# Layer normalization by column strips, and modulation rows of layer 1 summed in groups of four

### Which function is being tuned?

```
def _layer_norm(x, g, b):
    xf = x.astype(F32)
    mu = jnp.mean(xf, -1, keepdims=True)
    var = jnp.mean(jnp.square(xf - mu), -1, keepdims=True)
    return ((xf - mu) * lax.rsqrt(var + LN_EPS) * g.astype(F32) + b.astype(F32)).astype(x.dtype)
...
    for l in range(DEPTH):
        mod = (jax.nn.silu(cvec) @ P['w_ada'][l] + P['b_ada'][l])[:, None, :]
        sh1, sc1, g1, sh2, sc2, g2 = jnp.split(mod, 6, axis=-1)
        ctx = None if caches is None else tuple(t[:, l] for t in caches)
        mix, ctx_tensors = _token_mixer(x * (1.0 + sc1) + sh1, P, l, ctx)
        x = _layer_norm(DN_ALPHA * x + g1 * mix, P['ln1_g'][l], P['ln1_b'][l])
        h = x * (1.0 + sc2) + sh2
        f = _dense_ffn(h, P, l // 2) if l % 2 == 0 else _moe_ffn(h, P, l // 2)
        x = _layer_norm(DN_ALPHA * x + g2 * f, P['ln2_g'][l], P['ln2_b'][l])
```

### What was edited?

The normalization squares the sums as they are (not centered), and forms the variance as mean square minus squared mean. Mean and mean square are summed in four strips of 32 columns of TensorE, each strip with 64 of the 256 tokens, so that the result is one row per strip; the arithmetic of the variance, the root and the reciprocal act on 64 columns instead of 256, and two sets of four products (spread) copy the mean and the reciprocal root to all partitions. The sums of one chunk pair's values and of the pair before's squares alternate. The modulation tiles of layer 1 are summed with two products each onto one 32-row strip, four tiles to a group; ScalarE copies the four rows out, and a small set of products turns them into columns. All six groups lie in the dense stage. The first down product of each bank starts the accumulation, and the zero products are gone.

```diff
@@ -67,7 +67,7 @@
 LATE_SLOTS = 3
 LATE_START = [0, 1]
 LATE_OF_UNIT = [[t for t in range(3 * u + 2, 3 * u + 5) if t < ADA_TILES] for u in range(DENSE_UNITS)]
-LATE_FIRST, LATE_MID = 8, 16
+LATE_GROUPS = ADA_TILES // 4
 
 MIX = [FIRST + EARLY * (l == 0) + GATES + ["up_a0", "up_a1", "up_b", "up_c"] + [f"out{i}" for i in range(4)]
        for l in range(L)]
...
@@ -129,6 +129,7 @@
     add("iota8", np.broadcast_to(np.arange(8), (P, 8)))
     add("order8", np.broadcast_to(np.arange(8) - 8.0 * NE * TOK * (np.arange(8) == FIXED), (P, 8)))
     add("sooner", np.broadcast_to((np.arange(NSP)[None, :] < np.arange(NSP)[:, None]).reshape(-1), (P, NSP * NSP)))
+    add("lead4", t[:, None] == 32 * np.arange(4)[None])
     return np.concatenate(parts, 1)
 
 
...
@@ -276,11 +277,13 @@
         def gate_tile(l, i):
 
             if l == 1 and i == 4:
-                return shaped(zeros[:, :], (2, TOK))
+                return shaped(picks[:, :], (2, TOK))
             return early_gates[i] if i < 4 else sg[:, 2 * i - 8:2 * i - 6, :]
 
         cut = carver(work, WORK)
-        merged, mtmp, yLN, rstd = cut(KC, TOK), cut(KC, TOK), cut(KC, TOK), cut(TOK)
+        merged, mtmp, yLN = cut(KC, TOK), cut(KC, TOK), cut(KC, TOK)
+        lnmean, lnvar, msq = cut(H), cut(H), cut(H)
+        MEAN_BANK = [5, 5, 0, 5]
 
         cut = carver(wide, WIDE)
         late_w = [cut(KC, TW) for _ in range(LATE_SLOTS)]
...
@@ -1035,32 +1027,60 @@
                 pe.wait_ge(sem("up_read"), 2 * l + 2)
                 rows_outer(l, [f"out{i}" for i in range(4)], merged, 4, ready=4 * l)
 
-            def late_rows(t0, t1):
-
-                for t in range(t0, t1):
+            def late_rows(g):
+
+                for t in range(4 * g, 4 * g + 4):
                     pe.wait_ge(sem("late_used"), t + 1)
-                    cols = bank[3 if t < LATE_FIRST else 2][:, 4 * t:4 * t + 4].rearrange("p (h s) -> p h s", h=2)
+                    rows, total = slice(32 * (t % 4), 32 * (t % 4) + 32), shaped(late_sum[t], (2, TW))
                     for st in range(2):
-                        for h in range(2):
-                            for x in range(2):
-                                a = 256 * st + P * h + H * x
-                                last = mm(cols[HALVES[x], h, st:st + 1], late_sum[t][:, a:a + H], C("ones")[:, 0:1],
-                                          start=True, stop=True)
-                    if t + 1 in (LATE_FIRST, ADA_TILES):
-                        last.then_inc(sem("ada_turned"), 1)
+                        last = mm(bank[2][rows, 0:TW], picks[:, 32 * st:32 * st + 32], total[:, st, :],
+                                  start=(st == 0), stop=(st == 1))
+                last.then_inc(sem("late_sum"), 1)
+
+            def late_turn(g):
+
+                pe.wait_ge(sem("late_row"), g + 1)
+                cols = bank[3][:, 16 * g:16 * g + 16].rearrange("p (k h s) -> p h k s", k=4, h=2)
+                for h in range(2):
+                    for x in range(2):
+                        a = P * h + H * x
+                        last = mm(cols[HALVES[x], h], rowbuf[:, g % 2, a:a + H], C("rows8"), start=True, stop=True)
+                if g == LATE_GROUPS - 1:
+                    last.then_inc(sem("ada_turned"), 1)
 
             def layer_norm(n):
 
-                for b, src, ready, done in ((0, yLN, "ln_y", "ln_mean"), (1, mtmp, "ln_sq", "ln_var")):
-                    if n == 1 and b == 1:
-                        late_rows(LATE_MID, LATE_MID + 1)
-                    for m in range(KC):
-                        if m % 2 == 0:
-                            pe.wait_ge(sem(ready), 4 * n + m // 2 + 1)
-                        last = mm(bank[b][:, 0:TOK], C("mean_d"), src[:, m, :], start=(m == 0), stop=(m == KC - 1))
-                    last.then_inc(sem(done), 1)
-                if n == 1:
-                    late_rows(LATE_MID + 1, ADA_TILES)
+                def strips(out, src, m):
+
+                    for g in range(4):
+                        a = 32 * g
+                        last = mm(out[a:a + 32], C("mean_d")[:, a:a + 32], src[:, m, 2 * a:2 * a + H],
+                                  start=(m == 0), stop=(m == KC - 1), skip_group_check=True)
+                    return last
+
+                def spread(out, rows):
+
+                    for g in range(4):
+                        last = mm(out[:, H * g:H * g + H], C("lead4")[:, g:g + 1].to_broadcast([P, P]), rows,
+                                  start=True, stop=True)
+                    last.then_inc(sem("ln_spread"), 1)
+
+                for c in range(5):
+                    if c < 4:
+                        pe.wait_ge(sem("ln_y"), 4 * n + c + 1)
+                        for m in (2 * c, 2 * c + 1):
+                            last = strips(bank[0][:, TOK:TOK + H], yLN, m)
+                        if c == 3:
+                            last.then_inc(sem("ln_mean"), 1)
+                    if c > 0:
+                        pe.wait_ge(sem("ln_sq"), 4 * n + c)
+                        for m in (2 * c - 2, 2 * c - 1):
+                            last = strips(bank[1][:, 0:H], mtmp, m)
+                last.then_inc(sem("ln_var"), 1)
+                pe.wait_ge(sem("ln_mean_in"), n + 1)
+                spread(bank[MEAN_BANK[n]], lnmean)
+                pe.wait_ge(sem("ln_rstd"), n + 1)
+                spread(bank[1][:, TOK:2 * TOK], lnvar)
 
             def gate_up(par, k, h_from=None, between=None):
 
...
@@ -1078,27 +1098,24 @@
                         between()
                 last.then_inc(sem("dense_gu_used"), 1)
 
-            def down(par, k, hid_count, final=False, between=None):
+            def down(par, k, hid_count, first=False, final=False, between=None):
                 pe.wait_ge(sem(f"full{3 * par + 2}"), k * 16 + DENSE_FULL[3 * par + 2])
                 pe.wait_ge(sem("dense_hid"), hid_count)
                 if final:
-                    last_rows(lambda m: bk(4 + m // 2, 2, TOK)[:, m % 2, :], slot2(3 * par + 2), hid[par],
-                              between).then_inc(sem("dense_d_used"), 1)
+                    last_rows(lambda m: bk(4 + m // 2, 2, TOK)[:, m % 2, :], slot2(3 * par + 2),
+                              hid[par]).then_inc(sem("dense_d_used"), 1)
                     return
                 for c in range(2):
                     for m in range(KC):
                         last = mm(bk(4 + m // 2, 2, TOK)[:, m % 2, :], slot2(3 * par + 2)[:, c, P * m:P * m + P],
-                                  hid[par][:, c, :], start=False, stop=False, skip_group_check=True)
+                                  hid[par][:, c, :], start=(first and c == 0 and m % 2 == 0), stop=False,
+                                  skip_group_check=True)
                         if between and m % 3 == 2:
                             between()
                 last.then_inc(sem("dense_d_used"), 1)
 
             def dense_mixer():
 
-                pe.wait_ge(sem("ln_y"), 4)
-                for b in range(4):
-                    mm(bank[4 + b][:, :], zeros[:, 0:P], zeros[:, :], start=True, stop=False,
-                       skip_group_check=True)
                 gate_up(0, 1, h_from=4)
 
                 def turn(i):
...
@@ -1108,16 +1125,20 @@
                         if par == 0 or not isinstance(i, int):
                             pe.wait_ge(sem("dense_hid"), i * 2 + (0 if par else 1))
                         gate_up(par, i + (1 if par else 2))
-                        down(1 - par, i + 1, i * 2 + (1 if par else 2))
+                        down(1 - par, i + 1, i * 2 + (1 if par else 2), first=(par == 1 and isinstance(i, int)))
 
                 done = [0]
 
                 def next_late():
 
-                    if done[0] == 0:
+                    g = done[0]
+                    done[0] += 1
+                    if g == 0:
                         pe.wait_ge(sem("dense_hid"), DENSE_UNITS - 1)
-                    late_rows(done[0], done[0] + 1)
-                    done[0] += 1
+                    if 0 < g <= LATE_GROUPS:
+                        late_turn(g - 1)
+                    if g < LATE_GROUPS:
+                        late_rows(g)
 
                 turn(0)
                 with pe.Fori(1, DENSE_UNITS // 2 - 1) as i:
...
@@ -1129,9 +1150,8 @@
                 gate_up(0, k + 1, between=next_late)
                 next_late()
                 down(1, k, DENSE_UNITS - 1, between=next_late)
-                assert done[0] == LATE_FIRST
-                down(0, k + 1, DENSE_UNITS, final=True, between=next_late)
-                assert done[0] == LATE_MID
+                assert done[0] > LATE_GROUPS
+                down(0, k + 1, DENSE_UNITS, final=True)
 
             def expert_mixer():
 
...
@@ -1450,12 +1470,10 @@
             def layer_norm(n):
 
                 for c in range(4):
-                    act.wait_ge(sem("ln_centered"), 4 * n + c + 1)
+                    act.wait_ge(sem("ln_y"), 4 * n + c + 1)
```

(78 more changed lines are left out.)

### Where does the old version spend its time?

How to read it: one execution, slowest core, us unless ns; L and a number is a source line. 1 busy time by engine, 2 the same in 40 slices (tenths; PEclk the granted TensorE clock), 3 DMA queues, 4 the chain that set the end, 5 groups by cost and what they waited for, 6 DMA issues and landing times.

```text
span 1882.6 us, 35935 instructions
## 1 busy us (share of the span) xinstructions
PE 1791.2 (95%) x16134; PEld 1385.3 (74%) x16134; DVE 562.2 (30%) x1373; ACT 232.6 (12%) x495; POOL 11.7 (1%) x24
## 2 busy tenths in 40 slices
PE   6998899999999999989998999999999999989896
PEld 4876688878888788878887888766676666557653
DVE  1244531259991234444234200110011010001103
ACT  0121121020000123123103000000000000000002
POOL 0000000000000000000000000000000000000000
PEclk8999999999999999999998999999999999999999
DMA  9434433347863432301355999999999999999893
GB/s 386 160 112 156 179 119 136 134 181 309 325 257 154 155 108 101 112 29 64 115 222 207 362 420 419 420 421 420 421 420 421 421 420 420 420 421 420 340 421 144
DMA packets 73753, 511.77 MB, mean 272 GB/s; under 512 B 9346, under 2 KB 10818, under 8 KB 12036
## 3 DMA queue, kind: packets, MB, share of 16 engines
q1 hardware_dynamic: 72964, 508.88, 67.3%
q0 software_dynamic: 640, 0.66, 0.1%
HBM read 507.79 MB, written 1.70 MB: 271 GB/s over the span
## 4 chain that ended last, share of the span: by engine, by line
PE 56%; DMA 4%; DVE 1%; SPq 1%; ACT 0%; issue 0%; DVEq 0%; ACTq 0%
PE bank L637 15%; PE bank L1224 11%; PE bank L1216 7%; PE bank L1266 5%; PE bank L1238 5%; DMA area<-in_moe 4%; PE bank L1021 3%; PE bank L1249 2%; PE bank L1277 1%; PE bank L1060 1%; SPq L559 1%; PE bank L861 1%; PE bank L821 1%; PE bank L845 0%; PE bank L1231 0%
## 5 line engine op out<-in xcount | busy, mean ns | idle before, releaser
L637 PE MATMUL bank<-hT,area 128*128 128x256 f32 (+1 forms) x2080 | 463.1, 383 | 2.4 <-DVE hT L1696 2.1
L637 PEld LDWEIGHTS bank<-hT,area 128*128 128x128 f32 (+1 forms) x2080 | 393.1, 190 | 64.7 <-issue 7.0
L1224 PE MATMUL bank<-area,mixer 128*64 128x256 f32 x2240 | 252.4, 380 | 11.7 <-DMA area<-in_moe 10.5
L1691 DVE TENSOR_TENSOR hT<-hT,bank 128x256 f32<-128x256 f32 (+1 forms) x154 | 61.0, 396 | 610.9 <-ACT hT L1620 535.4
L1224 PEld LDWEIGHTS bank<-area,mixer 128*64 128x64 f32 x2240 | 163.4, 137 | 102.5 <-issue 33.3
L1216 PEld LDWEIGHTS bank<-mixer,area 128*64 128x64 f32 x3584 | 150.1, 137 | 18.0 <-issue 17.1
L1216 PE MATMUL bank<-mixer,area 128*64 128x96 f32 x3584 | 158.0, 247 | 0.6 <-ACT mixer L1609 0.6
L1266 PE MATMUL bank<-area,hT 128*64 128x512 f32 x560 | 126.9, 595 | 2.3 <-DMA area<-in_moe 2.3
L637 PEld LDWEIGHTS bank<-mixer,area 128*128 128x128 f32 x896 | 103.3, 192 | 6.3 <-issue 6.2
L637 PE MATMUL bank<-mixer,area 128*128 128x128 f32 x896 | 104.7, 275 | 0.0
L1238 PE MATMUL bank<-area,hT 128*128 128x512 f32 (+1 forms) x224 | 103.0, 603 | 0.0
(11 more groups left out here) (319 smaller groups left out, 1492.6 us busy)
## 6 DMA issues: line engine op xcount, KB each, us to landing
area<-in_moe SPq DMA_DIRECT2D x336, 1024.0 KB, 21.4
area<-in_mix SPq DMA_DIRECT2D x62, 1024.0 KB, 4.8
area<-in_ada SPq DMA_DIRECT2D x48, 1024.0 KB, 5.7
area<-in_dense SPq DMA_DIRECT2D x33, 1024.0 KB, 7.0
cst<-in_cst SPq DMA_DIRECT2D x1, 2235.5 KB, 19.7
xT<-in_xT SPq DMA_DIRECT2D x1, 1024.0 KB, 16.4
out_yT<-xT SPq DMA_DIRECT2D x4, 256.0 KB, 2.3
mixer<-in_wbB SPq DMA_DIRECT2D x2, 256.0 KB
```

The lines of the kernel that those rows point to most:

```text
L637: last = mm(out, a, b, start=(n == 0), stop=(n == len(pairs) - 1), **kw)
L1224: last = mm(out[64 * g:64 * g + 64], x[:, c, 64 * g:64 * g + 64], m8(tiles[g])[:, c, :], start=(c == 0), stop=(c == KC - 1))
L1691: mul = lambda o, a, b: v.tensor_tensor(o, a, b, ALU.mult)
```

### How fast was the old version?

| | |
|---|---|
| time, median of three | 1880.46 us |
| profiled execution, its own time | 1884.41 us |
| span of the profiled execution | 1882.6 us |
| TensorE matmul busy | 1791.2 us (95%) |
| VectorE busy | 562.2 us (30%) |
| ScalarE busy | 232.6 us (12%) |
| mean granted TensorE clock | 0.984 |

### What was expected?

The prediction took TensorE and the engines it waits for to set the time where the change acts. 12 us saved in four normalizations less 10 us lost to modulation rows gave 2 us less: 1878.5 us, range 1869 to 1887.

### Faster or slower?

Change in run time: -1.2%.

The changed kernel took 1861.40 us (median of four, 1859.20 to 1863.76), the kernel before 1881.20 us beside it: ratio 0.9883, 95% interval 0.9869 to 0.9898, or 19.8 us less.

What follows compares the result with a forecast made beforehand.

Steps and rivals of the forecast that it cites:

- The modulation tiles: Dense stage: all 24 tiles there, a group about 3 us with 0.3 for its turn, 20 us, 10 more than before.
- The narrow products: Sums of each normalization: 128 instructions of 64 columns in four strips at 33 ns, 4.2 us in all.
- The rest of the chain: Behind the sums: 0.7 us variance and root, half a microsecond reciprocal, four subtractions of 0.62 us, 2.3 us spreading, scaling, semaphores.
- The order of the variance: Normalizations: squares no longer wait for the mean; the last normalization gains most by this, 4 us.
- The zero products: First normalization: they lie inside the wait, ending 0.37 us before it does, so removing them alone gives nothing.
- The rival named for the other side: Normalizations: narrow instructions at 45 ns give back 1.5 us each, time 1885 us; chance of slower 0.27.

### Why was the prediction wrong?

The forecast was 2 us less, from 12 us saved in the normalizations and 10 us lost in the dense stage to the modulation tiles. Measured were 19.8 us less; in the traces the normalizations saved 19.7 us and the dense stage, instead of losing, gained 1.5.

**The main cause.** TensorE runs products on different 32-column strips side by side. The two sums of the first normalization took 2.38 us as 128 narrow products on four strips, and 7.33 us as the same 128 products on one strip. With these sums alone on one strip the kernel took 1880.39 us, the time of the kernel before (1882.29 us beside it), and on four 1861.40 us. With the normalization changed and the tiles summed as before it took 1865.01 us, so the normalizations carry about three quarters of the gain (0.88 of 1.17 per cent). Between the traces of before and after, the four normalizations shrink by 4.86, 5.31, 4.85 and 4.67 us.

**The modulation tiles: wrong, and the larger error.** The prediction took it that the four instructions of a tile, all on one strip, hold up those of the next tile (a tile is one of the 24 modulation tiles, four to a group), so that a group costs 3.3 us with its turn and the dense stage loses 10 us. In the trace the first instructions of all four tiles begin within about 0.04 us, although the program issues tile after tile; a group took 1.02 us, 1.36 us with its turn (609.88 to 611.24), and the dense stage fell from 241.22 to 239.75 us, although it took in all 24 tiles instead of 16 and began at a granted clock of 0.50. With all tiles forced onto one strip a group took 3.57 us, the dense stage 255.09 us and the kernel 1874.45 us: what the prediction had charged is what the tiles cost without overlap. The prediction's evidence, pairs of instructions that alternate strips (125 ns each, two at a time), fits both readings and could not decide between them. The Trainium skill, page "TensorE: Matmul & The Clock Gate", section "The mechanism", says that matmuls start and end strictly in the order of issue; here, with the order of issue taken from the kernel's text, a tile that is issued later starts 0.02 us after the first and 0.22 us ahead of the first tile's second instruction, so by this trace that holds at most within a strip. The Trainium skill's page "TensorEngine Tiling (Array Packing)", section "Key Properties", says that tiles operate independently, and with that the 2.38 us against 7.33 agree.

**The narrow products: right in kind, mis-sized.** The prediction took 33 ns for an instruction of 64 columns on four strips, below the 39 ns of one-column products and the 44 ns of 96-column products on two strips (64 columns wide), and 4.2 us for both sums. The 128 starts span 2.16 us, 17 ns each. On one strip the same instruction took 56 ns, so the strips give 3.3 times. By the 56 ns, 96 columns on one strip would take 84 ns (an estimate), so the 44 ns of two strips were already about half of one strip's time, and scaling them by columns and strips (44 x 64/96 x 2/4 = 15 ns) would have come close; the rate of one-column products, on 64-column weights, did not bind the narrower ones.

**The rest of the chain: nearly right.** Variance, root, shorter reciprocal (0.54 us against 1.75), four subtractions, spreading and scaling were put at 6 us behind the sums; 5.2 us were measured (7.72 less 2.52 us to the first use of the sums). The root runs beside the spreading of the mean and the first subtraction, which the prediction added up.

**The order of the variance: no gain by itself.** Squares that need no mean, with wide sums and no spreading, took 13.49 us from first sum to first product and the kernel 1886.12 us, against 12.58 us and 1882.29 us for the kernel before. The same order with the narrow sums on one strip took 12.67 us. It pays with four strips, where the sums of both kinds fit one behind the other in 2.38 us and leave one row per strip, so that the reciprocal works on 64 columns (0.54 us against 1.75).

**The zero products: a term that changed with the rest.** The prediction said that removing them alone gives nothing, because in the kernel before they ended 0.37 us inside the wait; that was not run. Put back into the changed kernel they stand on the path: its first normalization took 10.77 us instead of 7.72, part of that at a granted clock of 0.50. The dense stage behind them took 237.53 us instead of 239.75, for without them its own first products run at 0.50. Together that is 0.8 us that their removal gains, by one trace of each. Likewise the eight old tiles that were hidden in the second normalization lengthen it by 1.5 us once its wait is short. The prediction counted the move of those tiles out of it as a loss only.

**The rival named for the other side** (instructions of 45 ns, 1885 us) was the wrong direction of doubt: the rate was off to the fast side.

### What carries over to other kernels?

Before costing narrow products, ask which 32-column strips they use: count the instructions of the fullest strip, since those of the others ran beside it here, also with four in a row issued to one strip. A short sum over partitions that stands in a wait gains from four strips with a quarter of the columns each, and what follows it then works on a quarter of the columns too; the price is the spreading and the subtractions behind it. When a wait is to be shortened, list the work hidden in it first, for that comes onto the path, and read the granted clock of the stage behind it: here the products behind the shorter wait began at half the clock.

### What was not expected of the hardware?

Instructions on different strips overtake each other: with four in a row on one strip, the next strip's first began about 0.02 us after the first, and sixteen instructions that took 3.57 us on one strip took 1.02 us on four, both up to the next full-width product. Narrow products on four strips run at 17 ns each, where the same products on one strip take 56 ns. Around the changed first normalization the granted clock was 0.50 for 6.8 us; around that of the kernel before, where TensorE was idle for 1.44 us ahead of the second sum and for 0.37 us at the end, it stayed at 1.00. With the zero products put back it still fell, for about 3 us; what in the change brings the fall is open.
